# Step 0 of the expert loop on one sample, the most picked experts kept in their columns

## The chip, the cores and the metric

The program runs on one core of a Trainium2 chip. The metric is the device time of one execution in microseconds (us); the smaller, the better. Engines go by the profile's names: PE is the matrix engine (PEld its weight loads), DVE the vector engine, ACT the scalar engine, POOL and SP the two others, of which SP issues most DMAs here.

## What is computed

One denoising step of a two-layer backbone on 256 tokens: 128 context tokens (sample 0) and 128 latent tokens (sample 1), 1024 wide. Layer 0 mixes with a bidirectional RWKV-7 scan (8 heads of 64) beside a convolution module, layer 1 with differential attention. Behind each mixer stands a mixture of experts; it is what the change is about:

```python
g_idx = jnp.argmax(g_logits, axis=-1)                  # one of 4 groups
e_in = e_logits of that group                          # 8 experts in a group
top_v, top_i = lax.top_k(e_in, 2)
gates = one_hot(eid) * g_p * softmax(top_v)            # 2 of 32 experts per token
hid = silu(h @ w_gate[e]) * (h @ w_up[e])              # 1024 -> 256
out = sum over e of (hid * gates[e]) @ w_down[e]       # 256 -> 1024
```

Each token picks 2 of 32 experts, so a layer has 512 picks. An expert's weights are 6144 float32 values in each of 128 partitions, 3 MB.

## The kernel before

**The expert loop.** `EW` holds four experts' weights at a time, one in each of four columns (`NC = 4`), with no second buffer. A step runs up to 32 tokens (`CH = 32`, a chunk) of each of its four experts, so the 128 positions of a step are four chunks of 32. On PE a step is: the gate and up product (L1267, in two halves of 32 records), the gather of the next step's tokens (L1232, a product of the rows `hb` with a selection matrix `sel`), the turning of the gates and of the hidden values (L1280, L1283), the scatter of the step before (L1243), and the down product (L1295). After the last step the last scatter (L1304) closes the sums.

**The loads.** SP issues 12 loads of 1 MB for a step with four new experts: first halves (`gu0`), second halves (`gu1`), and `down`. A load into a column whose expert stays the same is skipped by a flag (`cond=fresh[c]`). Since each column has one buffer, `gu0` of the next step is issued when PE is done with `gu0` of this step (`gu0_done`), and so on for `gu1` and `down`; all twelve go through one queue in order.

**Which experts, in which step.** `first_keys` and `first_ranks` look at sample 0 alone, before sample 1 is normalized, and choose four experts for step 0, whose loads then start early (`early`). Before the change these are the least picked experts of sample 0 that have a pick at all (the key grows with the count, and zero counts get a million added). Step 0 takes the first 32 picks of these four in both samples. The remaining chunks of all experts stand in order of expert number, and column c gets chunks c·steps to (c+1)·steps - 1 of that list, so an expert with several chunks stays in its column for as many steps.

**The order around step 0.** DVE routes sample 1 (`route`), makes the positions and the selection matrix of step 0 for both samples (`choose`), then the table of experts (`meta`, which SP, PE, ACT and DVE wait for), then the positions of the later steps and the gates. PE gathers step 0 after `choose`, and the loop starts behind `meta`. In step 0 the scatter adds zeros.

**The mixer of layer 0.** The scan is solved for 8 units (sample, direction, half of the heads) of four heads each, in seven levels (`LEVELS`): each level squares a triangular 128 x 128 matrix and applies it to 64 right-hand sides. The squaring for the last level is L1011, the last two applications are L1029. PE, DVE and ACT work through a fixed list (`WKV`) in which two units overlap, and the convolution's DVE instructions (L2036) and the conditioning's products (L805) are put in between.

**The mixer of layer 1.** Its input projection runs six column groups for two samples (L1321, 16 records for each). The weights of the first group are loaded early, those of the second and the third by SP at L311, behind the wait for the last norm of layer 0 (`x_new`), the router's weights and the two caches.

Of the kernel before, what the change touches and what calls it, by code (L numbers as in the profile page):

```python
# [19 lines left out]
P = 128  # L20
# [167 lines left out]
def build(nc, a, o):  # L188
# [61 lines left out]
    BK2 = Banks(ps, [6], S("filled_side"), {"dve": S("drained_side")})  # L250
# [92 lines left out]
    LEVELS = 7  # L343
    STEPS = ["gram", "rhs"] + list(range(LEVELS)) + ["out"]
# [47 lines left out]
    for key in WKV:  # L392
# [48 lines left out]
    def plan_moe(l):  # L441
        for h2 in range(2):
            BK.add(("hb", l, 0, h2), "act")
        for h2 in range(2):
            BK.add(("xT", f"e{l}", 1, h2), "act" if h2 == 0 else "dve")
        BK.add(("lg", l, 1), "dve")
        for h2 in range(2):
# [3 lines left out]
        for kind in ("base", "eid"):  # L451
            BK2.add((kind, l), "dve")
# [150 lines left out]
    R_EID, R_F, R_RF, R_F4 = 952, 1004, 1036, 1068  # L603
    R_FLAG, R_D = R_ZERO, R_ZERO + 64
# [24 lines left out]
    def _(sp):  # L629
# [26 lines left out]
        for l in range(2):  # L656
# [18 lines left out]
            with sp.Fori(1, steps) as it:  # L675
# [9 lines left out]
                sp.wait_ge(S(f"down{l}"), it * 2 + 2)  # L685
                for c in range(NC):
                    load("down", *DN, c, expert[c], cond=fresh[c])
            if l == 0:
                sp.wait_ge(S("x_new"), norm_no(0, 1, 1) + 1)
# [3 lines left out]
                for i in range(FIRST_OF_1 + 1, len(chunks)):  # L693
# [10 lines left out]
    def _(pool):  # L704
# [63 lines left out]
        for l in range(2):  # L768
# [4 lines left out]
            pool.wait_ge(S(f"down{l}"), 6)  # L773
# [20 lines left out]
    def _(pe):  # L794
# [201 lines left out]
        def wkv_level(u, j):  # L996
# [6 lines left out]
            else:  # L1003
                BK.wait_drained(pe, ("LX", u, j - 1, 1) if j <= LEVELS - 2 else ("X", u, j - 1))
            if j == LEVELS - 2:
                for a2 in range(2):
                    BK.wait_drained(pe, ("LT", u, j, a2))
                    key = ("LT", u, j + 1, a2)
                    BK.wait_free(pe, key)
                    for i in (2 * a2, 2 * a2 + 1):  # L1010
                        mm = pe.matmul(BK.bank(key)[:, (i % 2) * P:(i % 2 + 1) * P], now[:, i, 0:P], lt[i],  # L1011
                                       start=True, stop=True)
                    mm.then_inc(filled, 1)
# [10 lines left out]
            else:  # L1024
                BK.wait_drained(pe, ("LT", u, j, 1))
                key = ("X", u, j)
                BK.wait_free(pe, key)
                for i in range(4):
                    mm = pe.matmul(BK.bank(key)[:, i * HD:(i + 1) * HD], lt[i], now[:, i, P:P + HD], start=True, stop=True)  # L1029
                mm.then_inc(filled, 1)  # L1030
# [23 lines left out]
        def wkv_out(u):  # L1054
# [5 lines left out]
            for i in range(4):  # L1060
                h = 4 * q + i
                mm = pe.matmul(ps[:, 6 + s, h * HD:(h + 1) * HD], MAT[:, q, i, 1, :], LX[:, q, LEVELS % 2, i, P:P + HD],
# [14 lines left out]
        def wkv_state(u):  # L1077
# [4 lines left out]
            for i in range(4):  # L1082
                fin = finq[:, i % 2, 2 * q + i // 2]
                h, dst = 4 * q + i, BK.bank(key)[0:HD, i * HD:(i + 1) * HD]
                pe.matmul(dst, LX[:, q, LEVELS % 2, i, P:P + HD], fin[:, 0, :], start=True, stop=False)
# [78 lines left out]
        def first_rows(l):  # L1164
# [4 lines left out]
            pe.matmul(bank[:, 32:64], rt_[0:32, R_NB:R_NB + P], ident[0:32, 0:32], start=True, stop=True)  # L1169
            pe.matmul(bank[:, 64:96], rt_[0:32, R_ZERO:R_ZERO + P], ident[0:32, 0:32], start=True, stop=True)\  # L1170
                .then_inc(filled, 1)
# [15 lines left out]
        def moe(l):  # L1187
# [5 lines left out]
            filled_side = S("filled_side")  # L1193
            rows(l, 0)
# [3 lines left out]
            turn_x(l, 1)  # L1198
            warm(6)
            logits(l, 1)  # L1200
            rows(l, 1)
            warm(12)
# [11 lines left out]

            side_free("base")
            pe.wait_ge(S("nchunks"), l + 1)
            bank, nb = side("base"), rt_[0:32, R_NB:R_NB + P]
            pe.matmul(bank[:, 0:32], nb, SU[0:32, 0:32], start=True, stop=True)
# [1375 lines left out]
```

## Time and profile before

| | before |
|---|---|
| median of 3 runs | 944.24 us (942.35 to 951.48) |
| the profiled execution | 949.07 us, span 947.3 us |
| mean granted clock of PE | 0.965 |
| PE busy | 851.7 us (90%) |
| DVE busy | 492.3 us (52%) |
| moved by DMA | 226.85 MB |

The span runs from the first to the last instruction; 1.8 us of the profiled execution lie around it. PE's busy share counts pipelined products and doesn't say that it is at its peak. Runs of this kernel lie up to 1% apart.

### The profile page before, as it was taken

To read this page: it belongs to the slowest core of one execution; us is meant where nothing else is said; L and a number is where in the kernel's file an instruction comes from. 1 tells how busy PE (TensorE), PEld (TensorE's weight loads), DVE (VectorE), ACT (ScalarE), POOL (GpSimd) and SP (SyncE) were. 2 spreads that over 40 slices of the span, in tenths; PEclk is the share of its full clock that TensorE was granted. 3 is DMA by queue.
4 is the path that set the end of the run, shared out by engine and by line. 5 is a ranking of instruction groups with operands and counts; after the bars stand their busy time and mean duration, and the time that the engine had idled before them with its cause. 6 is when DMAs were issued, how large, how long until landed. Compare 5 with 4: busy or idle time off the path is not lost. (4 is left out here: it accounts for less than half of the span.)

```text
span 947.3 us, 14602 instructions
## 1 busy us (share of the span) xinstructions
PE 851.7 (90%) x5328; PEld 523.9 (55%) x5328; DVE 492.3 (52%) x1287; ACT 195.8 (21%) x546; POOL 42.0 (4%) x62
## 2 busy tenths in 40 slices
PE   3899989999999989988899969799889987999993
PEld 1687865777677766573344436344555652544351
DVE  1244689888864674775234326011265771532256
ACT  0125632222211311120011102001462210110110
POOL 1000230000010000000000001000000000000000
PEclk9999999999999989999899979999979998999997
DMA  9931279564454510099989772843200599989961
GB/s 366 417 166 67 89 277 396 206 237 182 181 193 168 202 50 15 18 422 420 401 329 425 285 325 66 349 151 144 104 1 1 213 421 420 378 346 404 423 277 44
DMA packets 29070, 226.85 MB, mean 239 GB/s; under 512 B 4104, under 2 KB 4520, under 8 KB 8032
## 3 DMA queue, kind: packets, MB, share of 16 engines
q1 hardware_dynamic: 25504, 214.57, 56.3%
q0 software_dynamic: 3520, 11.66, 3.7%
q8 instruction: 29, 0.48, 0.2%
q14 instruction: 17, 0.14, 0.0%
HBM read 286.74 MB, written 2.39 MB: 305 GB/s over the span
## 5 line engine op out<-in xcount | busy, mean ns | idle before, releaser
L1267 PE MATMUL ps<-arena 128*32 128x512 f32 x960 | 115.9, 632 | 26.1 <-DMA arena<-in_w_exp 24.0
L1452 ACT ACTIVATE arena<-ps 128x256 f32<-128x256 f32 (+1 forms) x122 | 47.9, 429 | 229.6 <-PE ps L830 135.1
L1267 PEld LDWEIGHTS ps<-arena 128*32 128x32 f32 x960 | 31.6, 115 | 106.8 <-issue 74.6
L1321 PE MATMUL ps<-arena 128*128 128x512 f32 x192 | 84.8, 601 | 5.8 <-issue 5.0
L914 PE MATMUL ps<-arena 128*128 128x256 f32 x368 | 81.6, 380 | 1.9 <-ACT arena L1460 1.9
L914 PEld LDWEIGHTS ps<-arena 128*128 128x128 f32 x368 | 69.0, 189 | 14.5 <-ACT arena L1460 2.1
L1232 PEld LDWEIGHTS ps<-arena 128*128 128x128 f32 x544 | 63.0, 193 | 17.8 <-issue 10.9
L830 PE MATMUL ps<-arena 128*128 128x128 f32 x432 | 62.3, 281 | 9.8 <-DVE arena L2510 4.7
L1232 PE MATMUL ps<-arena 128*128 128x128 f32 x544 | 66.6, 280 | 4.4 <-DVE arena L2326 4.4
L1021 PE MATMUL ps<-arena 128*128 128x192 f32 x320 | 64.5, 348 | 4.8 <-DVE arena L2052 2.4
L2420 DVE TENSOR_SCALAR arena<-arena 128x256 f32<-128x256 f32 x15 | 4.4, 296 | 120.5 <-ACT arena L1669 120.0
L830 PEld LDWEIGHTS ps<-arena 128*128 128x128 f32 x432 | 49.6, 145 | 30.3 <-issue 7.6
L1021 PEld LDWEIGHTS ps<-arena 128*128 128x128 f32 x320 | 54.7, 199 | 20.6 <-issue 12.4
L1321 PEld LDWEIGHTS ps<-arena 128*128 128x128 f32 x192 | 36.7, 193 | 52.6 <-issue 52.6
L805 PE MATMUL ps<-arena 128*32 128x512 f32 x384 | 51.1, 636 | 14.7 <-DMA arena<-in_cst 12.8
L1295 PE MATMUL ps<-arena 128*32 128x512 f32 x480 | 54.6, 595 | 0.0
L1243 PE MATMUL ps<-arena 128*128 128x512 f32 x120 | 54.0, 592 | 0.0
L2036 DVE SCALAR_TENSOR_TENSOR arena<-arena 128x256 f32<-128x256 f32 x120 | 52.4, 481 | 0.0
L2134 DVE COPY arena<-ps 128x256 f32<-128x256 f32 x80 | 33.8, 423 | 27.2 <-PE ps L1021 27.1
L2433 DVE COPY arena<-ps 128x512 f32<-128x512 f32 x15 | 10.4, 694 | 59.4 <-PE ps L1295 59.4
L1669 ACT ACTIVATE arena<-ps 128x256 f32<-128x256 f32 x15 | 5.8, 386 | 153.9 <-PE ps L1267 153.9
L1295 PEld LDWEIGHTS ps<-arena 128*32 128x32 f32 x480 | 13.9, 109 | 38.4 <-issue 38.4
(340 smaller groups left out, 1113.9 us busy)
## 6 DMA issues: line engine op xcount, KB each, us to landing
arena<-in_w_exp SPq DMA_DIRECT2D x180, 1024.0 KB
arena<-in_mod_w SPq DMA_DIRECT2D x24, 2048.0 KB, 7.7
arena<-in_od_in_w SPq DMA_DIRECT2D x6, 2048.0 KB, 11.4
arena<-in_ev_in_w SPq DMA_DIRECT2D x5, 2048.0 KB, 28.7
arena<-in_ev_out_w SPq DMA_DIRECT2D x2, 2048.0 KB, 7.4
arena<-gate_rows POOLq DMA_DIRECT2D x8, 512.0 KB, 6.3
arena<-in_ln POOLq DMA_DIRECT2D x4, 1024.0 KB, 11.0
arena<-in_od_out_w SPq DMA_DIRECT2D x2, 2048.0 KB, 7.9
```

What stands on the lines that cost most here:

```text
L805: mm = pe.matmul(bank[q:q + 32, :], cond[:, k, :], w[:, k, :], start=(k < 4), stop=(k >= 4), skip_group_check=True)
L830: mm = pe.transpose(bank[:, n * P:(n + 1) * P], t, ident)
L914: mm = pe.matmul(bank[:, n * 256:n * 256 + 256], slot(("evin", i // 4))[:, k, (i % 4) * P:(i % 4 + 1) * P], hT[:, k, :], start=(k == 0), s ...
L1021: mm = pe.matmul(BK.bank(key)[:, (i % 2) * 192:(i % 2) * 192 + 192], lt[i], now[:, i, :], start=True, stop=True)
L1232: mm = pe.matmul(ps[:, 4 + k // 4, (k % 4) * P:(k % 4 + 1) * P], hb[:, s, k * P:(k + 1) * P], sel[:, s, :], start=(s == 0), stop=(s == 1))
L1243: mm = pe.matmul(ps[:, 2 * s + half, :], tG[:, s * P:(s + 1) * P], ysb[:, half * 512:(half + 1) * 512], start=False, stop=False, skip_grou ...
L1267: mm = pe.matmul(ps[32 * c:32 * c + 32, 6, :], xg[:, k, 32 * c:32 * c + 32], EW[:, c, k * 512:(k + 1) * 512], start=(k == 0), stop=(k == K ...
L1295: mm = pe.matmul(ps[32 * c:32 * c + 32, 4 + half, :], tH[:, f * P + 32 * c:f * P + 32 * c + 32], w, start=(f == 0), stop=(f == 1), skip_gr ...
L1321: mm = pe.matmul(BK.bank(key), hT[:, k, s * T:(s + 1) * T], slot(("odin", c))[:, k, :], start=(k == 0), stop=(k == KT - 1))
L1452: BK.drained_by(A(out, take(key)[:, 0:n], ACT.Copy), key)
L2036: ins = STT(out, src, w, out, ALU.mult, ALU.add)
L2134: own.inc(V.tensor_copy(new[:, pair, 0:P], src[:, :, 0:P]))
```

## The change

Step 0 is taken out of the loop on every engine ("peeled") and works on sample 0 alone. `first_keys` now ranks by falling count, so that step 0 has the four experts that sample 0 picks most, up to 32 of its picks each. Their further chunks (the rest of sample 0 and all of sample 1) stay in the column of step 0 for the first steps; the chunks of the other experts follow in order of expert number in what is left of the columns. The selection for step 0 is made before sample 1's routing (`first_slots`), its gather goes over sample 0 only, and its gate and up product is issued between the small products that the table of experts needs. On DVE the positions of step 1 and the table of experts come before the gates of step 0. Step 0 has no scatter.

Three other edits ride along. In the scan's last level only the part of the triangular matrix that is not zero is used: a 64 x 64 block squared instead of 128 x 128, and 64 rows updated in place. SP loads the second and third group of layer 1's input weights right after the last scatter's products (`summed`) instead of behind `x_new`. Twelve products that only keep PE busy (`warm(12)`, `warm(6)`) are gone.

```diff
-                for a2 in range(2):
-                    BK.add(("LT", key[1], kind + 1, a2), "act")
+                BK.add(("LT", key[1], kind + 1), "act")
...
-                    sp.wait_ge(S(f"gu{h}_done{l}"), it + 1)
+                    sp.wait_ge(S(f"gu{h}_done{l}"), it)
...
             if l == 0:
+                sp.wait_ge(S("summed"), 2 * NS)
+                load_chunk(sp, FIRST_OF_1 + 1)
+                load_chunk(sp, FIRST_OF_1 + 2)
                 sp.wait_ge(S("x_new"), norm_no(0, 1, 1) + 1)
...
+                for i in range(4):
+                    mm = pe.matmul(BK.bank(key)[early, i * HD:(i + 1) * HD], now[:, i, early], lt[i][:, late],
+                                   start=True, stop=True)
...
+                for i in range(4):
+                    mm = pe.matmul(BK.bank(key)[late, i * HD:(i + 1) * HD], LT[early, q, j % 2, i, 0:HD],
+                                   now[early, i, P:P + HD], start=True, stop=True)
...
+            pe.wait_ge(S("selected_first"), l + 1)
+            for h2 in range(2):
+                key = ("g0", l, h2)
...
+                for n in range(4):
+                    k = 4 * h2 + n
+                    mm = pe.matmul(BK.bank(key)[:, n * P:(n + 1) * P], hb[:, 0, k * P:(k + 1) * P], sel[:, 0, :],
+                                   start=True, stop=True)
...
+            pe.wait_ge(S(f"gu0_loaded{l}"), 64)
+            gate_up(xg, 0)
+            side_free("tot")
+            pe.wait_ge(S("nchunks"), l + 1)
+            pe.matmul(side("tot")[:, 0:1], ones[0:32, :], sc[0:32, 33:34], start=True, stop=True).then_inc(filled_side, 1)
+            gate_up(xg, 1)
+            side_free("base")
+            pe.wait_ge(S("based"), l + 1)
...
+            gate_up(xg, 2)
+            gate_up(xg, 3)
+            side_free("eid")
+            pe.wait_ge(S("ended"), l + 1)
...
+            pe.wait_ge(S(f"gu1_loaded{l}"), 64)
+            for k in range(4, KT):
+                gate_up(xg, k)
...
+            gather(1)
+            BK2.wait_drained(pe, ("eid", l))
+            pe.wait_ge(S(f"gates{l}"), 1)
+            turn(0)
+            down(0)
...
+            with pe.Fori(1, steps) as n:
...
-                own.link(TT(col(35), col(35), cst[0:32, C_COL:C_COL + 1], ALU.add))
+                read(STT(col(35), bank[0:32, 0:1], -32.0, cst[0:32, C_COL:C_COL + 1], ALU.mult, ALU.add), "first")
...
+            own.link(STT(col(34), col(33), sc[0:32, 48:49], col(37), ALU.min, ALU.mult))
...
+            BK.wait_filled(dve, ("g0", l, 1))
+            choose(1, 0)
...
+            sig(V.memset(sc[:, 62:64], 0.0), f"meta{l}")
+            hidden(0)
+            gathered(1)
...
+            gates(0, 3, place)
+            step_end(0)
```

`col(34)` is the number of chunks that an expert of step 0 keeps in its column: its remaining chunks, at most the number of steps.

## Rows read from the trace of the kernel before

**Rows 1.** The page, chain of work that ended last, shares by line.
```profile
DMA arena<-in_w_exp 5%; PE ps L1267 4%; PE ps L1232 2%; PE ps L1295 2%; PE ps L1243 2%; SPq L662 1%; DVE arena L1850 0%; DVE arena L1834 0%; DVE arena L1835 0%; DVE arena L1807 0%; DVE arena L1845 0%; SPq L678 0%; SPq L676 0%; PE ps L1283 0%; PE ps L1280 0%
```
**Rows 2.** DMA queues, 396 to 580 us, then 740 to 940: packets, MB, share.
```profile
q1 hardware_dynamic: 8208, 59.77, 79.6%
...
q1 hardware_dynamic: 9360, 66.59, 81.2%
```
**Rows 3.** Timeline of PE, layer 0's expert loop: start, us, instruction, count, idle before.
```profile
444.68 3.62 PE L1267 MATMUL ps<-arena 128*32 128x512 f32 x32
453.94 5.64 PE L1267 MATMUL ps<-arena 128*32 128x512 f32 x32 [5.64 <-DMA arena<-in_w_exp]
...
511.47 3.65 PE L1267 MATMUL ps<-arena 128*32 128x512 f32 x32 [1.03 <-DMA arena<-in_w_exp]
...
526.15 7.06 PE L1267 MATMUL ps<-arena 128*32 128x512 f32 x64
...
544.24 3.62 PE L1267 MATMUL ps<-arena 128*32 128x512 f32 x32
555.28 6.17 PE L1267 MATMUL ps<-arena 128*32 128x512 f32 x32 [7.42 <-DMA arena<-in_w_exp]
...
572.60 3.70 PE L1304 MATMUL ps<-arena 128*128 128x512 f32 x8
```
**Rows 4.** Timeline of PE, layer 1's expert loop.
```profile
787.88 3.65 PE L1267 MATMUL ps<-arena 128*32 128x512 f32 x32 [0.48 <-DMA arena<-in_w_exp]
797.82 6.07 PE L1267 MATMUL ps<-arena 128*32 128x512 f32 x32 [6.30 <-DMA arena<-in_w_exp]
...
870.48 7.06 PE L1267 MATMUL ps<-arena 128*32 128x512 f32 x64
...
894.24 5.34 PE L1267 MATMUL ps<-arena 128*32 128x512 f32 x32 [2.04 <-DMA arena<-in_w_exp]
...
928.82 3.70 PE L1304 MATMUL ps<-arena 128*128 128x512 f32 x8
```
**Rows 5.** Busy time by stretch, step 1 of layer 0; last three: granted clock, DMA, GB/s.
```profile
445.00:471.00 26.00, 20.36 (x144) 8.66 (x140) 6.98 (x17) 2.36 (x5) 0.00 (x0) 0.87 1.01 422
```
**Rows 6.** Timeline of SP: expert loads of layer 0 (first twelve) and layer 1 (all).
```profile
400.58 7.06 SPq L662 DMA_DIRECT2D arena<-in_w_exp  x12
...
744.29 168.49 SPq L662 DMA_DIRECT2D arena<-in_w_exp  x96
```
**Rows 7.** Timeline of DVE around step 0 of layer 0.
```profile
413.69 0.19 DVE L2244 TENSOR_TENSOR arena<-arena 128x32 f32<-128x32 f32 x1
...
425.36 0.23 DVE L2381 SCALAR_TENSOR_TENSOR arena<-arena 128x64 f32<-128x64 f32 x1
425.62 0.23 DVE L2382 TENSOR_TENSOR arena<-arena 128x64 f32<-128x64 f32 x1
...
434.14 1.75 DVE L2422 RECIPROCAL arena<-arena 128x256 f32<-128x256 f32 x1
```
**Rows 8.** Timeline of PE in the scan.
```profile
195.94 1.16 PE L1011 MATMUL ps<-arena 128*128 128x128 f32 x8
196.94 1.00 PE L1029 MATMUL ps<-arena 128*128 128x64 f32 x8
197.78 0.61 PE L830 MATMUL ps<-arena 128*128 128x128 f32 x4
...
212.41 0.28 PE L1085 MATMUL ps<-arena 128*64 128x64 f32 x2
212.53 0.28 PE L1086 MATMUL ps<-arena 128*64 128x64 f32 x2
```
**Rows 9.** Busy time over the whole scan: PE, PEld, DVE, ACT, POOL, clock, DMA, GB/s.
```profile
142.00:372.00 230.00, 219.72 (x1576) 165.49 (x1576) 169.60 (x447) 48.55 (x140) 13.91 (x26) 0.98 0.49 187
```
**Rows 10.** Timeline of PE and SP, layer 1's input projection.
```profile
605.21 70.52 PE L1321 MATMUL ps<-arena 128*128 128x512 f32 x160 [5.02 <-issue]
...
589.96 44.85 SPq L311 DMA_DIRECT2D arena<-in_od_in_w  x5
```

More of the change, by code:

```diff
@@ L450, in plan_moe @@
             BK.add((kind, l), "dve")
-        for kind in ("base", "eid"):
+        for kind in ("tot", "base", "eid"):
             BK2.add((kind, l), "dve")
@@ L2139, in wkv_level @@
                                  now[:, :, P:P + HD], ALU.add), key)
+            else:
+                key, late = ("X", u, j), halves_of(UNITS[u][1])[1]
+                BK.drained_by(TT(now[late, :, P:P + HD], take(key)[late, 0:256].rearrange("p (i n) -> p i n", i=4),
+                                 now[late, :, P:P + HD], ALU.add), key)
         def finals(z):
@@ new lines, in moe @@
+            later = rv(R_SL, 64, "p (s n) -> p s n", s=NS)
+            pos = take(("pos", l))[:, 0:64].rearrange("p (s n) -> p s n", s=NS)
+            read(TT(later, pos, both(rv(R_TK, 32)), ALU.subtract), "pos")
+            side_read(TS(sc[:, 40:41], side("tot")[:, 0:1], 1.0 / NC, None, ALU.mult), "tot")
+            own.link(TS(rv(R_KV, MAXS), upto(MAXS), sc[:, 40:41], None, ALU.is_lt))
+            own.link(V.tensor_reduce(total, rv(R_KV, MAXS), AX, ALU.add))
+            own.link(STT(col(34), col(33), sc[0:32, 48:49], col(37), ALU.min, ALU.mult))
@@ new lines, in moe @@
+            own.inc(TS(sc[:, 50:51], total, -float(P), float(CH), ALU.mult, ALU.add))
+            own.inc(TS(sc[:, 49:50], total, float(P), None, ALU.mult))
+            own.link(TS(rv(R_TC, 1), total, float(NC), None, ALU.mult))
+            moved = rv(R_T4, 64, "p (s n) -> p s n", s=NS)
+            own.inc(TT(moved, later, both(rv(R_B1, 32)), ALU.add))
+            bank = side("base")
+            own.inc(V.tensor_copy(col(41), bank[0:32, 80:81]))
+            side_read(V.tensor_copy(BS, bank[:, 0:73]), "base")
@@ new lines, in moe @@
+            own.link(TT(rv(R_T4, 64), P2, rv(R_SL, 64), ALU.mult))
+            for pick, v in enumerate((R_T, R_T4)):
+                own.inc(V.tensor_reduce(sc[:, 42 + 2 * pick:44 + 2 * pick], rv(v, 64, "p (s n) -> p s n", s=NS), AX, ALU.add))
+            own.wait()
+            at, chunk, column, lin = sc[:, 42:46], sc[:, 6:10], sc[:, 10:14], rv(R_LIN, 4)
+            over = lambda v, n: v.rearrange("p (t o) -> p t o", o=1).broadcast_to([P, 4, n])
+            under = lambda v, n: v.rearrange("p (o c) -> p o c", o=1).broadcast_to([P, 4, n])
@@ new lines, in moe @@
+            own.link(V.tensor_reduce(lin, ge4, AX, ALU.add))
+            own.link(TT(lin, lin, chunk, ALU.add))
+            own.inc(STT(at, lin, float(P), at, ALU.mult, ALU.add))
+            own.link(TT(ge3, over(lin, 3), under(sc[:, 52:55], 3), ALU.is_ge))
+            own.link(V.tensor_reduce(column, ge3, AX, ALU.add))
+            own.link(STT(at, column, sc[:, 50:51], at, ALU.mult, ALU.add))
+            own.link(STT(at, at, 1.0, other, ALU.add, ALU.mult))
+            own.link(TS(at, at, 1.0, None, ALU.subtract))
```

435 lines of the change are left out of this document (229 added, 206 removed).

## The prediction

> **What bounds the kernel now.** I read the chain that ended last first. Among its shares the expert weights' DMA is the largest single item, and the expert loop's lines on PE (L1267, L1232, L1295, L1243) come right behind it [rows 1]: the loop is bound by PE in some steps and by the loads in others. Which step is which shows in PE's timeline. A step that waits for nothing lasts 544.24 - 526.15 = 18.1 us [rows 3]. Others wait in the middle of the gate and up product: 5.64 us in step 1 of layer 0, 1.03 us in step 4, 7.42 us in step 6 [rows 3], and 6.30 and 2.04 us in steps 1 and 6 of layer 1 [rows 4]. A long wait also costs granted clock: the 32 records after it take 5.3 to 6.2 us instead of 3.62 [rows 3, 4], and over the waiting stretch the mean clock is 0.87, which is a mix of 2.4 and 1.2 GHz [rows 5].
>
> Why those steps? The picks come from the inputs, not from the trace, so I counted them with the reference and followed the kernel's own arithmetic. New experts by step, before: layer 0: 4, 4, 2, 1, 3, 1, 4; layer 1: 4, 4, 2, 1, 3, 2, 3, 2. That is 19 and 21 experts of 3.146 MB, 59.77 and 66.06 MB; the queue moved 59.77 and, with 0.52 MB of output, 66.59 MB [rows 2]. The waits lie exactly at the steps with 4 and 3 loads. With the queue full it moves 422 GB/s [rows 5], which is 2.485 us for a load of 1 MB and 29.8 us for a step with four new experts, against PE's 18.1.
>
> The same count for the changed kernel: the experts of step 0 are 7, 2, 0, 3 (layer 0) and 14, 11, 10, 8 (layer 1), and they keep 4, 1, 2, 1 and 2, 3, 4, 2 chunks. New experts by step: **layer 0: 4, 0, 2, 2, 3, 4, 3; layer 1: 4, 0, 0, 2, 2, 4, 4, 4.** The number of steps stays 7 and 8. The sum falls by one expert a layer, but the loads move from the second step to the last ones, where each step brings only experts with a single chunk.
>
> **The scan, -6 us.** Per unit, four squarings of 128 x 128 start 1.00 us before the next group, 0.25 us each, and four applications 0.84 us, 0.21 each [rows 8]. Products with 64 columns of weights and 64 moving follow each other by 0.12 us in the same stretch [rows 8]. Four of each at 0.12 cost 0.48, so a unit saves 0.52 + 0.36 = 0.88 us and eight units 7.0 us. PE is busy for 219.72 of the 230 us of the scan and DVE for 169.60 [rows 9], so most of it counts; bounds 2 (the next wait, for DVE, takes the rest) and 7, and I take 6. The ACT copy halved, and the DVE addition on half of the partitions, lie beside PE. For the last applications, where the moving width stays 64, the row speaks for a gain, since only the weights' columns shrink. The Trainium skill, "TensorE: Matmul & The Clock Gate", section "Back-to-back issue gap", gives an isolated gap by the moving columns alone; by that rule the applications would gain nothing and the term would be about -4. Its section "LDWEIGHTS (loading the stationary operand)" has the load's time go with the weights' columns, which the 0.21 against 0.12 us bears out.
>
> **Step 0, some 2 us earlier in both layers.** The loads start when they did (the key and the ranks lose and gain one or two DVE instructions of 0.2 us, even; two of three small products go into one). The first scatter of zeros is gone, 3.7 us of PE by its twin L1304 [rows 3], and gate-up starts some ten us sooner, since it needs neither sample 1 nor the table. But the loads and DVE now set the pace. SP issues at 400.58 [rows 6]; twelve loads end near 432, the first four near 414, the second four near 424. Gate-up's first half runs from about 415 to 421 between the small products, its second half from 424 to 428. DVE has, from sample 1's picks at 413.9 [rows 7] to the selection of step 1, about 50 small instructions. A dependent one takes 0.26 us [rows 7], one that waits for nothing about half; with 30 and 20 of them, two turns through PE at 0.7 and 1.1 for the selection it is ready at about 427 to 428. Then come the table (11 instructions, 2.4 us), the hidden values (3 us, of which the reciprocal is 1.75 [rows 7]), a copy of 0.7, five small ones, and the gates 1.5. PE waits for those gates before it turns: near 436 or 437. Two turns, ACT's copy and the down product follow (32 records, 3.6 us as in gate-up [rows 3]), and one loop entry near 1 us: **step 1 starts at 442 instead of 444.68 [rows 3], bounds 440 and 445.** What is queued behind the gates on DVE is the end of step 0, and PE is the one who waits. In layer 1 SP issues at 744.29 [rows 6], 343.7 us later, which gives 785.7; before, step 1 was due 0.48 us ahead of 787.88 [rows 4], at 787.4.
>
> **Layer 0's loop, -1 us.** Step 1 loses its wait: the steps follow at 442, 460.1, 478.2, 496.3. From step 4 on the loads set the time. In rows with one or two loads before, the last gate-up load of a step lands 8.9 to 9.2 us later than the transfers themselves take, counted from the start of the step before: 894.24 - 870.48 - 6 x 2.485 = 8.9 [rows 4], 555.28 - 526.15 - 8 x 2.485 = 9.2 [rows 3]. It is the time in which SP issues the down loads, reads the next flags and gets going. From the start of step 3 the queue then holds gate-up of step 4 (6 MB), down of 4 (3), gate-up (8) and down (4) of 5 and gate-up of 6 (6): 27 MB, 67.1 us. The last of it lands at 478.2 + 9 + 67.1 = 554.3. From such a landing to the last scatter it takes 572.60 - 555.28 = 17.3 us [rows 3], so the loop ends at 571.6 instead of 572.60. POOL's loads for the next norm, 2 MB, fall into steps 2 and 3; they may push this out by up to 3 us, an earlier step 0 draws it in by 2.
>
> **Layer 1's input projection, -5.5 us.** PE waits 5.02 us before the second group [rows 10], whose weights SP asks for at 589.96 [rows 10], behind the caches and beside POOL's loads. The change asks for two groups near 576, when the last scatter is done and the queue is empty; 4 MB take 10 us and are there by 589, ahead of the need at 600. SP is moved past nothing else: the wait for the last norm stands behind these loads. The wait goes, and up to 1 us of low clock with it. The next group's loads have 28 us of products ahead of them, so nothing takes the wait's place; bounds -4 and -6.
>
> **Layer 1's loop, +17 us.** Steps 1 to 4 run without a wait (0, 0, 2 and 2 new experts; two are 6 MB, 14.9 us against 18.1), so step 4 starts at 785.7 + 3 x 18.1 = 840.0. Then gate-up of 5 (8 MB), down (4) and gate-up of 6 (8), down of 6 (4) and gate-up of 7 (8) stand in one queue: 32 MB, 79.5 us. PE releases each buffer before the queue gets to it, so there is no pause: 840.0 + 9 + 79.5 = 928.5, and 17.3 us more to the last scatter, 945.8 instead of 928.82 [rows 4]. Bounds: 12 (landing sooner, step 0 at its early bound, a full queue 2% faster) and 20 (step 0 late, a slower granted clock in the waits). While this runs, the queue idles early in the loop, in steps 0 to 2: the loads that were spread have been put at the end, and one buffer a column leaves no way to fetch ahead.
>
> **The sum.** -6 - 1 - 5.5 + 17 = **+4.5 us**. The profiled execution, 949.07 us with 1.8 us around its span, would take 953.6. It lies 4.8 above the median, which is no part of the change, so I add to the median: 944.24 + 4.5, **949 us**. The terms' bounds give -7 -3 -6 +12 = -4 and -2 +2 -4 +20 = +16; not all will fall on one side.
>
> **The rivals.**
> 1. Waits by a price list, 940 us. Each 4-load step costs only what it costs in isolation before (about 10 us, 7.42 and the slow records [rows 3]), a 3-load step 1.2 to 3.9. Layer 0 then has 15 us of waits instead of 19, layer 1 31 instead of 15: -4 and +16; with step 0's -2.7 and -1.7, the scan and the projection -4 in all. For it: the rows are measured. Against it: in them the queue was empty before, or empty after; three in a row have no such relief.
> 2. Only the bytes count, 913 us. One expert less a layer is 7.5 us of transfers, twice; with step 0 (4.4), the scan and the projection about -31. It needs the loop to be load-bound throughout, and step 5 of layer 0, without a wait [rows 3], says no. It is also what the change looks like if the table of picks were other than I counted.
> 3. Step 0 waits for DVE, 959 us: slower. The chain of small instructions is longer than I have it and step 1 starts 5 us later than 442, in both layers. Since the last steps' loads hang on that start, it counts in full: +10. It decides from about 447 on. For it: 30 links by 0.26 are counted, not seen, and the engines' hand-overs are guesses. Against it: many of them don't wait.
> 4. The scan gains nothing, 955 us: DVE, 74% busy over the scan [rows 9], takes over as the bound wherever PE is freed. By the page's rule on moving columns a third of the term would be missing, 951 us.
>
> **How the numbers follow.** What can't be told from no change here is about 1%, 9.4 us. Chances: forecast 0.56; rival 1 0.14; rival 2 0.07; rival 3 0.13; rival 4 0.10. Faster by over 1% (under 934.8) is rival 2 and a little of rival 1, 0.10. Slower by over 1% (over 953.7) is rival 3, most of 4 and the forecast's upper part, 0.28. The rest, 0.62, is within. The range takes in rival 1 and the greater part of 3 and 4: 937 to 959.
>
> **What would show it.** In PE's timeline of the changed kernel: no wait in step 1 of either loop; waits of about 3 and 5 us in both halves of gate-up in steps 6 and 7 of layer 1, which last near 30 us each; the full queue from step 4 on and an empty one in step 2; step 1 near 442 less the scan's gain. In the projection no wait after the first group. DMA moves 6.3 MB less. Wrong would be: other counts of new experts by step, steps 5 to 7 near 18 us, or step 1 more than 4 us away.

## The result and the profile after

The changed kernel takes 959.2 us (median of 4 runs, 955.64 to 961.78) against 945.12 of before in the same runs: **ratio 1.0124, 95% interval 1.0091 to 1.0157**. The two medians alone lie 14.1 us apart, which that interval takes in. A later series gave 1.0116 (1.0085 to 1.0147). So it is slower by 11 to 12 us. Both intervals exclude no change, and both reach a little below 1%. The forecast was 949, +4.5, with "within 1%" the likeliest. The ratio times the 944.24 that it started from is 955.9, near the upper end of the range of 937 to 959. The profiled execution took 961.78 us, its span 960.0 against 947.3: +12.7.

I read four places of the trace of after: the first expert load of each layer and the last scatter of each (L1347). They cut the span into scan, loop, projections and attention, loop. In the changed kernel gate-up is L1213, the gather L1224, the turns L1231 and L1234, the scatter L1337, the down product L1246, the expert loads L670, and layer 1's input projection L1364. First SP's timeline: the first loads, and between them the two groups of input weights.

```profile
400.56 2.64 SPq L670 DMA_DIRECT2D arena<-in_w_exp  x5
...
577.25 0.81 SPq L311 DMA_DIRECT2D arena<-in_od_in_w  x2
...
737.79 34.73 SPq L670 DMA_DIRECT2D arena<-in_w_exp  x20
```

The loads of layer 0 begin when they did [rows 6]; of the scan's 6 us nothing is seen here. From the last scatter of layer 0 to layer 1's first load it took 744.29 - 572.60 = 171.7 us [rows 3, 6]; now 737.79 - 573.52 = 164.3. The weights are asked for 12.7 us sooner [rows 10], and PE's timeline has no wait for them any more:

```profile
584.71 7.12 PE L1364 MATMUL ps<-arena 128*128 128x512 f32 x16
...
594.00 46.25 PE L1364 MATMUL ps<-arena 128*128 128x512 f32 x107 [0.63 <-ACT arena L1503]
```

PE's timeline of layer 0, after (columns as in rows 3):

```profile
423.95 5.34 PE L1213 MATMUL ps<-arena 128*32 128x512 f32 x32 [3.02 <-DMA arena<-in_w_exp]
...
436.42 0.41 PE L1231 MATMUL ps<-arena 128*128 128x128 f32 x2 [3.36 <-DVE arena L2418]
...
437.53 5.34 PE L1246 MATMUL ps<-arena 128*32 128x512 f32 x32 [0.47 <-ACT arena L1717]
...
442.68 7.07 PE L1213 MATMUL ps<-arena 128*32 128x512 f32 x64
...
479.97 3.65 PE L1213 MATMUL ps<-arena 128*32 128x512 f32 x32 [0.92 <-DMA arena<-in_w_exp]
484.95 3.65 PE L1213 MATMUL ps<-arena 128*32 128x512 f32 x32 [1.33 <-DMA arena<-in_w_exp]
...
504.84 3.65 PE L1213 MATMUL ps<-arena 128*32 128x512 f32 x32 [1.59 <-DMA arena<-in_w_exp]
...
532.17 6.05 PE L1213 MATMUL ps<-arena 128*32 128x512 f32 x32 [4.60 <-DMA arena<-in_w_exp]
...
557.03 5.34 PE L1213 MATMUL ps<-arena 128*32 128x512 f32 x32 [3.83 <-DMA arena<-in_w_exp]
...
573.52 3.70 PE L1347 MATMUL ps<-arena 128*128 128x512 f32 x8
```

Step 1 starts at 442.68 instead of 444.68 and has lost its wait of 5.64 us [rows 3]. PE stands still for 3.36 us ahead of it, for the gates that DVE makes (L2418), and the down product behind that wait takes 5.34 us for 32 records. Step 3 now waits 0.92 and 1.33 us, step 4 1.59, and the steps after it wait longer: from step 3 on every step waits for loads. The last scatter is 0.9 us later than before. Layer 1:

```profile
780.76 7.05 PE L1213 MATMUL ps<-arena 128*32 128x512 f32 x64
...
835.04 7.06 PE L1213 MATMUL ps<-arena 128*32 128x512 f32 x64
...
854.40 3.65 PE L1213 MATMUL ps<-arena 128*32 128x512 f32 x32 [1.09 <-DMA arena<-in_w_exp]
864.35 5.51 PE L1213 MATMUL ps<-arena 128*32 128x512 f32 x32 [6.30 <-DMA arena<-in_w_exp]
...
884.23 5.34 PE L1213 MATMUL ps<-arena 128*32 128x512 f32 x32 [3.15 <-DMA arena<-in_w_exp]
894.16 5.96 PE L1213 MATMUL ps<-arena 128*32 128x512 f32 x32 [4.60 <-DMA arena<-in_w_exp]
...
914.04 3.65 PE L1213 MATMUL ps<-arena 128*32 128x512 f32 x32 [2.70 <-DMA arena<-in_w_exp]
923.98 6.41 PE L1213 MATMUL ps<-arena 128*32 128x512 f32 x32 [6.29 <-DMA arena<-in_w_exp]
...
941.53 3.70 PE L1347 MATMUL ps<-arena 128*128 128x512 f32 x8
```

Steps 1 to 4 run at 18.1 us without a wait. Then both halves of gate-up wait in each of the last three steps, which take 27.8, 30.3 and 30.2 us (from the moment PE is ready, 853.31, 881.08 and 911.34, to the next such moment or the last scatter). The stretches of busy time say the same from the queue's side. The three lines are the loads of layer 1's step 0, the end of step 0 with the start of step 1, and the last steps; the last three columns are granted clock, DMA share, GB/s:

```profile
738.00:768.00 30.00, 25.40 (x190) 16.04 (x190) 22.42 (x109) 6.99 (x19) 0.00 (x0) 0.89 0.99 402
768.00:792.00 24.00, 20.16 (x158) 10.25 (x158) 11.63 (x30) 2.85 (x6) 0.00 (x0) 0.86 0.06 24
840.00:930.00 90.00, 65.88 (x440) 26.59 (x432) 20.74 (x48) 7.08 (x15) 0.00 (x0) 0.87 1.01 421
```

The queue is full, then nearly empty, then full for 90 us, at the 422 GB/s of [rows 5], while PE is busy for 65.88 of them. The chain that ended last has more of the experts' DMA too, but not as the shares by line, 5% [rows 1] and 18%, seem to say. These are the shares by engine on the page of before and on that of after, and by line on that of after:

```profile
PE 10%; DMA 5%; SPq 2%; DVE 2%; issue 1%; DVEq 0%
...
PE 63%; DMA 20%; DVE 9%; SPq 4%; issue 3%; ACT 2%; DVEq 0%; ACTq 0%
DMA arena<-in_w_exp 18%; PE ps L1364 9%; PE ps L925 8%; PE ps L1213 8%; PE ps L1032 6%; PE ps L816 4%; PE ps L1246 3%; PE ps L1224 3%; PE ps L841 3%; SPq L670 2%; DMA arena<-in_vec 2%; PE ps L1337 2%; PE ps L867 2%; PE ps L1438 1%; DVE arena L2166 1%
```

Before, the shares sum to 20%: the chain could be followed back only to 762 us, into layer 1's loop. After, it covers the whole span. From 762 us on the experts' DMA has 48.5 us of it before (21.01 + 13.44 + 14.08, in steps 1, 4 and 6 of layer 1) and 63.0 after (19.20 + 22.12 + 21.67, in steps 5 to 7).

From first load to last scatter, layer 1 went from 184.53 to 203.74 us. So in this pair of executions: scan 0.0, layer 0's loop +0.9, the stretch to layer 1's loads -7.4, layer 1's loop +19.2, sum +12.7.

### The profile page after: what moved, and what is told of

Its sections match the earlier page's. It is cut to its first block, busy times and chain, and to the rows that moved or that the text cites. A ratio compares the mean times of both kernels' runs of the same rounds, so it can differ in the third digit from the quotient of the medians.

```text
span 960.0 us, 14309 instructions
## 1 busy us (share of the span) xinstructions
PE 846.6 (88%) x5212; PEld 504.3 (53%) x5212; DVE 492.3 (51%) x1321; ACT 193.5 (20%) x540; POOL 41.9 (4%) x62
## 2 busy tenths in 40 slices
DMA packets 28208, 220.58 MB, mean 230 GB/s; under 512 B 4008, under 2 KB 4424, under 8 KB 7936
## 3 DMA queue, kind: packets, MB, share of 16 engines
q1 hardware_dynamic: 24640, 208.28, 54.1%
## 4 chain that ended last, share of the span: by engine, by line
PE 63%; DMA 20%; DVE 9%; SPq 4%; issue 3%; ACT 2%; DVEq 0%; ACTq 0%
DMA arena<-in_w_exp 18%; PE ps L1364 9%; PE ps L925 8%; PE ps L1213 8%; PE ps L1032 6%; PE ps L816 4%; PE ps L1246 3%; PE ps L1224 3%; PE ps L841 3%; SPq L670 2%; DMA arena<-in_vec 2%; PE ps L1337 2%; PE ps L867 2%; PE ps L1438 1%; DVE arena L2166 1%
## 5 line engine op out<-in xcount | busy, mean ns | idle before, releaser
L1213 PE MATMUL ps<-arena 128*32 128x512 f32 x960 | 128.0, 682 | 44.4 <-DMA arena<-in_w_exp 44.2
L1213 PEld LDWEIGHTS ps<-arena 128*32 128x32 f32 x960 | 32.0, 122 | 130.6 <-issue 73.7
L1495 ACT ACTIVATE arena<-ps 128x256 f32<-128x256 f32 (+1 forms) x110 | 43.8, 442 | 212.2 <-PE ps L841 133.3
L1364 PE MATMUL ps<-arena 128*128 128x512 f32 x192 | 83.0, 592 | 0.8 <-ACT arena L1503 0.6
L925 PEld LDWEIGHTS ps<-arena 128*128 128x128 f32 x368 | 69.0, 189 | 14.5 <-ACT arena L1503 2.1
L841 PE MATMUL ps<-arena 128*128 128x128 f32 x432 | 62.4, 281 | 11.8 <-DVE arena L2623 4.7
L841 PEld LDWEIGHTS ps<-arena 128*128 128x128 f32 x432 | 49.5, 144 | 33.2 <-issue 8.4
L816 PE MATMUL ps<-arena 128*32 128x512 f32 x384 | 51.1, 636 | 15.0 <-DMA arena<-in_cst 12.9
L1032 PEld LDWEIGHTS ps<-arena 128*128 128x128 f32 x320 | 53.6, 196 | 18.5 <-issue 10.6
L1224 PEld LDWEIGHTS ps<-arena 128*128 128x128 f32 x480 | 54.7, 191 | 12.9 <-issue 12.9
L1364 PEld LDWEIGHTS ps<-arena 128*128 128x128 f32 x192 | 36.1, 189 | 46.4 <-issue 46.4
L1246 PE MATMUL ps<-arena 128*32 128x512 f32 x480 | 58.4, 629 | 0.9 <-ACT arena L1717 0.9
L1224 PE MATMUL ps<-arena 128*128 128x128 f32 x480 | 57.6, 278 | 0.0
L1337 PE MATMUL ps<-arena 128*128 128x512 f32 x104 | 46.8, 592 | 0.0
L1246 PEld LDWEIGHTS ps<-arena 128*32 128x32 f32 x480 | 14.6, 114 | 41.6 <-issue 40.0
```

The source lines that it names most:

```text
L816: mm = pe.matmul(bank[q:q + 32, :], cond[:, k, :], w[:, k, :], start=(k < 4), stop=(k >= 4), skip_group_check=True)
L841: mm = pe.transpose(bank[:, n * P:(n + 1) * P], t, ident)
L925: mm = pe.matmul(bank[:, n * 256:n * 256 + 256], slot(("evin", i // 4))[:, k, (i % 4) * P:(i % 4 + 1) * P], hT[:, k, :], start=(k == 0), s ...
L1032: mm = pe.matmul(BK.bank(key)[:, (i % 2) * 192:(i % 2) * 192 + 192], lt[i], now[:, i, :], start=True, stop=True)
L1213: mm = pe.matmul(ps[32 * c:32 * c + 32, 6, :], xs[:, k, 32 * c:32 * c + 32], EW[:, c, k * 512:(k + 1) * 512], start=(k == 0), stop=(k == K ...
L1224: mm = pe.matmul(ps[:, 4 + k // 4, (k % 4) * P:(k % 4 + 1) * P], hb[:, s, k * P:(k + 1) * P], sel[:, s, :], start=(s == 0), stop=(s == 1))
```

## The experiments

Ten kernels were run, in three groups, each group beside runs of before on the same chip (before: 947.41, 947.14 and 946.78 us). Differences in us are ratios times 947; a difference between two of the runs is uncertain by some 4 us. In the expectations VectorE is DVE, TensorE is PE and GpSimd is POOL.

**1. The early input weights alone.** Before, with this edit alone:

```diff
+                sp.wait_ge(S("summed"), 2 * NS)
+                load_chunk(sp, FIRST_OF_1 + 1)
+                load_chunk(sp, FIRST_OF_1 + 2)
...
-                for i in range(FIRST_OF_1 + 1, len(chunks)):
+                for i in range(FIRST_OF_1 + 3, len(chunks)):
```

> The kernel before, with one edit of the change: the second and third group of layer 1's input weights are asked for right after the last scatter's products. From the changed kernel's trace, where the stretch from the last scatter of layer 0 to layer 1's first expert load is 7.4 us shorter, the forecast is a gain of 7.4 us here too (6 to 8), with no wait between the first and the second group. Rival: the gain belongs to the other edits (the later caches, fewer loads in the way), and the wait moves to a later group: a gain of 2 to 4 us.

Measured: 942.02 us, ratio 0.9946 (0.9916 to 0.9976), -5.1, where 7.4 was expected; the interval takes in both, and the rival's 2 to 4 as well. The rival's sign isn't there: in this trace PE runs the projection from 591.33 on without a wait for weights, and the stretch from layer 0's last scatter to layer 1's first load is 734.38 - 570.85 = 163.5 us, 8.2 shorter than before. The term of -5.5 holds without the new loop.

**2. The scan alone.** Before, with the edits of the last level (a squaring of one 64 x 64 block, an update of 64 rows) alone; their lines stand in the diff of the change.

> The kernel before, with the scan's edit alone. In the changed kernel's trace the squarings take 0.61 us instead of 0.98 for four and the last applications 0.60 instead of 0.84, 4.9 us in all for eight units, yet layer 0's first expert load is issued at the same time as before; stretches at half the granted clock stand where the gain goes. Theory A, the low clock takes it: a gain of 1 to 3 us, first expert load at 398 to 400, and more time at half clock inside the scan than the 5 us lost in the kernel before. Theory B, the low clock was chance in that one trace: a gain of 4 to 5 us. Theory C, DVE is the next bound: no gain, and PE's waits for DVE in the scan grow by some 5 us while the clock stays up.

Measured: 941.71 us, ratio 0.9945 (0.9919 to 0.9972), -5.2. In the timed runs the scan gains what was forecast, though the first pair of traces shows nothing. Theory C falls, and theory A's sign, more clock lost than before, is missing; that leaves theory B, though the interval reaches into A's 1 to 3 us. PE's timeline of after has the shorter groups (in rows 8 the squarings and the applications take 1.00 and 0.84 us to the next group; here 196.62 - 196.01 = 0.61 and 200.55 - 199.95 = 0.60):

```profile
196.01 0.68 PE L1022 MATMUL ps<-arena 128*64 128x64 f32 x8
196.62 1.10 PE L1039 MATMUL ps<-arena 128*128 128x64 f32 x8
...
199.95 0.68 PE L1046 MATMUL ps<-arena 64*64 64x64 f32 x8
200.55 1.10 PE L1066 MATMUL ps<-arena 128*128 128x64 f32 x8
```

That is 0.63 us a unit and 5.0 for eight, not 0.88 and 7.0: the four products of a group follow each other by 0.15 us (0.61 / 4), not by the 0.12 of [rows 8] that was put in. The last applications gain 0.24 us a group of it, with the same 64 moving columns. By the isolated gap of the Trainium skill, "TensorE: Matmul & The Clock Gate", section "Back-to-back issue gap", which goes by the moving columns alone, they would gain nothing; the trace differs, and the measurement decides. The same section of the Trainium skill has the spacing in a stream of products set by the weight load as well, and with that the trace agrees: the weights went from 128 columns to 64. What hid the gain in the first pair is in part the granted clock. Busy time of after in three stretches of the scan (PE's busy time comes first behind the comma, the granted clock third from the end):

```profile
246.00:252.00 6.00, 6.00 (x32) 5.30 (x34) 3.64 (x13) 1.32 (x6) 0.00 (x0) 0.72 0.06 18
...
338.00:350.00 12.00, 11.90 (x49) 9.40 (x49) 9.37 (x15) 1.34 (x4) 0.14 (x1) 0.57 0.00 0
...
368.00:374.00 6.00, 5.94 (x22) 3.57 (x21) 3.50 (x9) 0.42 (x2) 0.00 (x0) 0.72 0.00 0
```

The same three of the scan alone:

```profile
246.00:252.00 6.00, 6.00 (x41) 5.06 (x44) 3.72 (x13) 0.98 (x4) 0.32 (x1) 1.00 0.36 146
...
338.00:350.00 12.00, 11.14 (x65) 9.10 (x66) 11.07 (x19) 1.26 (x4) 0.54 (x1) 0.86 0.06 14
...
368.00:374.00 6.00, 6.00 (x15) 2.65 (x14) 5.13 (x12) 0.41 (x2) 0.53 (x1) 1.00 0.04 14
```

Over 100 to 400, in stretches of 2 us, I added up the length times what is missing of the full clock: after loses 8.5 us there, the scan alone 1.7, before 5.1. The 3.4 us between after and before are the greater part of the 5.0 that the first pair doesn't show; the rest stays open. The scan alone has its first load at 396.46, 4.1 us sooner than before, of which 3.4 are clock. So at an equal loss of clock the traces show less than the timed runs.

**3. Both, with before's expert loop.** The changed kernel with its loop (and the table and key that belong to it) taken back; what is left of the change is experiments 1 and 2 together. The products that only keep PE busy are back with it (`warm(12)` and `warm(6)`, 18 in each layer); no run puts them back alone.

> The changed kernel with its expert loop taken back: the kernel before with the scan's edit and the early input weights. If the new loop is what makes the change slower, this one is faster than both: the two gains add up to 8 to 11 us, 935 to 937 us. The difference to the changed kernel is then the price of the new loop, some 22 us. Rival: the edits get in each other's way, and it stands within 3 us of the kernel before.

Measured: 938.61 us, ratio 0.9906 (0.9876 to 0.9937), -8.9. That is in the 8 to 11 us that were expected, and it is faster than both kernels. Against this version the new loop costs 1.0116 / 0.9906, which is 2.1% or 20 us.

**4. Fewer bytes in the loop.** The changed kernel with smaller down loads in the loop, 256 of 2048 values a partition:

```diff
-                    load("down", *DN, c, expert[c], cond=fresh[c])
+                    load("down", DN[0], DN[0] + 256, c, expert[c], cond=fresh[c])
```

> The changed kernel, with the down loads inside the loop cut to 256 of 2048 values per partition (the down products of the later steps then run on what was there; output is not the reference's). No product, wait or order changes, only the bytes. If the full queue sets the last steps' time, a step with four new experts needs 8.5 MB, 21 us, instead of 12 MB, 30 us: layer 0's loop ends about 12 us and layer 1's about 14 us earlier, 933 us in all (928 to 940), and the three last steps of layer 1 sum to about 74 us instead of 92. Rival: the steps are long for PE's own waits and low clock after them; then the time stays within 4 us of the changed kernel's 959.

Measured: 928.01 us (two runs), ratio 0.9794 (0.9729 to 0.9859), some 30 us below the changed kernel, where 26 were expected. PE's timeline, layer 1:

```profile
845.85 6.34 PE L1213 MATMUL ps<-arena 128*32 128x512 f32 x32 [6.28 <-DMA arena<-in_w_exp]
...
867.26 3.65 PE L1213 MATMUL ps<-arena 128*32 128x512 f32 x32 [0.41 <-DMA arena<-in_w_exp]
...
891.95 5.49 PE L1213 MATMUL ps<-arena 128*32 128x512 f32 x32 [6.33 <-DMA arena<-in_w_exp]
...
908.58 3.70 PE L1347 MATMUL ps<-arena 128*128 128x512 f32 x8
```

The work on PE is the same, and layer 1's loop falls from 203.74 to 908.58 - 721.18 = 187.4 us, layer 0's from 172.96 to 557.71 - 398.12 = 159.6. The number of loads is the same too: the queue moves 48.24 MB in layer 1's loop, which is 4 experts whole and 16 with the smaller down load. The last three steps sum to 72.6 us (expected 74; after 88.2), so they are set by bytes in the queue, as forecast, and the rival falls. But they are not 21 us each: they take 27.3, 18.7 and 26.6, and steps 5 and 7 keep a wait of 6.3 us before the second half of gate-up. That is as long as its four loads of 1 MB take, less the first half on PE: 4 x 2.485 - 3.62 = 6.3.

**5. Nothing held.** Step 0 peeled, on sample 0 and the most picked experts, but none keeps its column:

```diff
-            own.link(STT(col(34), col(33), sc[0:32, 48:49], col(37), ALU.min, ALU.mult))
+            own.link(TS(col(34), col(37), 0.0, None, ALU.mult))
```

> The changed kernel with the count of held chunks set to 0 for every picked expert, so that step 0 stays peeled, on sample 0 alone and on the four most picked experts, and the table and the order stay, but no expert keeps its column. By the picks the loads per step become 4, 4, 1, 4, 3, 4, 3 in layer 0 (23 experts, after: 18) and 4, 4, 3, 3, 2, 4, 3, 3 in layer 1 (26, after: 20). Theory A (the time of a loop is set step by step by its loads, 2.49 us per 1 MB, and the empty steps in front save little of what they could): the bytes of the empty steps come back in the middle of the loops; layer 0 about +22, layer 1 about +11, together 33 +- 6: 992 us. Theory B (all that counts is how many experts stand in the last three or four steps, and the early steps are free): layer 0 has 14 instead of 12 there, layer 1 12 instead of 14, so about 0 in sum: 955 to 965. Theory C (holding is what makes the new loop slow, by crowding the loads at its end, so that without it the loop is no slower than before's): 940 to 950.

Measured: 994.17 us, ratio 1.0505 (1.0462 to 1.0549), some 36 us above the changed kernel. PE's timeline, the last scatter of each layer:

```profile
593.89 3.70 PE L1347 MATMUL ps<-arena 128*128 128x512 f32 x8
...
972.67 3.70 PE L1347 MATMUL ps<-arena 128*128 128x512 f32 x8
```

The queue of the expert loads moved 242.89 MB instead of 208.28: 11 experts of 3.146 MB, as counted. Theory A holds in size and place, and theories B and C fall: layer 0's loop takes 593.89 - 398.48 = 195.4 us (+22), layer 1's 972.67 - 758.83 = 213.8 (+12 by the repeat in experiment 8). The held columns are what makes the peeled loop bearable; they are not its fault.

**6. The gates early.** The changed kernel with DVE's block for step 0's gates ahead of step 0's hidden values:

```diff
+            dve.wait_ge(S("route_exp"), 4 * l + 4)
+            own.link(V.reciprocal(two(22), two(20)))
...
+            gates(0, 3, place)
             hidden(0)
             gathered(1)
-            dve.wait_ge(S("route_exp"), 4 * l + 4)
-            own.link(V.reciprocal(two(22), two(20)))
...
-            gates(0, 3, place)
             step_end(0)
```

> The changed kernel with the five small operations and step 0's gates put ahead of step 0's hidden values on VectorE; in the changed kernel they come behind it, and TensorE waits 3.36 us for them (436.42). VectorE stands idle 1.68 us ahead of the hidden values, the block takes 2.6 us, so the hidden values come about 1 us later and the turn some 2.6 us sooner. Theory A (step 1's start moves every later step with it, since the loads of the last steps are issued from the steps before them): step 1 starts 2.6 us sooner in each layer and all of it is kept to the end: -5 us (4 to 6), ratio to the changed kernel 0.995. Rival: the loads at the end of the loop form one queue that the earlier start doesn't move, or VectorE's hidden values, later by 1 us, take the place of the gates: 0 to -2 us.

Measured: 949.09 us, ratio 1.0021 (0.9993 to 1.0049): 9 us faster than the changed kernel, nearly twice what theory A gave. PE's timeline, layer 0 and the end of layer 1:

```profile
433.11 0.38 PE L1231 MATMUL ps<-arena 128*128 128x128 f32 x2
...
434.72 3.64 PE L1246 MATMUL ps<-arena 128*32 128x512 f32 x32 [0.48 <-ACT arena L1717]
438.18 5.77 PE L1213 MATMUL ps<-arena 128*32 128x512 f32 x52
...
932.07 3.70 PE L1347 MATMUL ps<-arena 128*128 128x512 f32 x8
```

The wait is gone. Counted from the first load the down product starts 3.0 us sooner (434.72 - 400.80 against 437.53 - 400.56), and it takes 3.64 us instead of 5.34: the granted clock during it is 1.00 instead of 0.67, a mix of 2.4 and 1.2 GHz. Counted from the first load, step 1 starts 438.18 - 400.80 = 37.4 us later instead of 42.1, in layer 1 38.2 instead of 43.0: 4.7 and 4.8 sooner. All of it reaches the end: the loops last 168.3 and 198.0 us, 4.9 and 5.0 less than the mean of the new loop below, and the timed runs give 9 us in two layers. The mechanism was right, its price was not.

**7. POOL's norm loads earlier.** The changed kernel, with these loads released by step 0 instead of step 1:

```diff
-            pool.wait_ge(S(f"down{l}"), 4)
+            pool.wait_ge(S(f"down{l}"), 2)
```

> The changed kernel with GpSimd's loads for the next norm (2 x 0.5 MB and 1 MB) released by step 0's down projection in place of step 1's. There the DMA engines are empty (433 to 442 us). Theory A (step 3's two waits in layer 0, 0.92 and 1.33 us, come from these 2 MB, which stand in front of step 3's experts): both waits vanish, and with them 2.2 us of layer 0; nothing in layer 1, where step 3 has no wait: -2 us. Rival (the bytes push the loads of a later step all the same, or step 2 now waits): 0, with waits in step 2 or 4 in place of step 3's.

Measured: 958.82 us, ratio 1.0090 (1.0057 to 1.0123), which can't be told from the changed kernel in the same runs. PE's timeline, layer 0:

```profile
479.37 7.06 PE L1213 MATMUL ps<-arena 128*32 128x512 f32 x64
...
503.44 3.65 PE L1213 MATMUL ps<-arena 128*32 128x512 f32 x32 [2.36 <-DMA arena<-in_w_exp]
...
555.61 6.26 PE L1213 MATMUL ps<-arena 128*32 128x512 f32 x32 [3.80 <-DMA arena<-in_w_exp]
...
573.01 3.70 PE L1347 MATMUL ps<-arena 128*128 128x512 f32 x8
```

Step 3's waits are gone, so they were the bytes of POOL's loads. But step 4 now waits 2.36 us instead of 1.59, which is the rival's sign. The last wait ends 555.61 - 401.05 = 154.6 us after the first load instead of 557.03 - 400.56 = 156.5. But the 32 records behind it ran 0.9 us longer at a lower clock, and 1 us is left: half of theory A, and too little to see in the time.

**8. The changed kernel again.** No edit.

> The changed kernel as it is, for another profiled execution beside the others of this call. Theory A (the stretches of low granted clock ahead of 400 us fall by chance and cost 2 to 9 us, and the scan's edit gains some 2.5 us of the profiled time at an equal share of them): the first expert load of layer 0 is issued between 396 and 401, sooner than 400.56 where less clock is lost than the 8.5 us of the first profile, and the loops repeat theirs, 173 us in layer 0 and 203.7 in layer 1 from that load to the last scatter, within 0.5 us. Rival (the other edits push the low stretches of this kernel, so that the scan gains nothing in it): the stretches and 400.5 repeat. In the timed runs 959 +- 3 us.

Measured: 958.52 us, ratio 1.0116 (1.0085 to 1.0147). The profiled execution loses 5.1 us of clock between 100 and 400, not all of it where the first one did (columns as in experiment 2):

```profile
246.00:254.00 8.00, 8.00 (x44) 6.80 (x48) 5.22 (x17) 1.80 (x7) 0.27 (x1) 0.79 0.27 112
302.00:308.00 6.00, 6.00 (x27) 5.71 (x28) 1.90 (x7) 0.56 (x2) 0.00 (x0) 0.72 0.40 169
338.00:350.00 12.00, 9.66 (x56) 7.86 (x56) 11.27 (x18) 1.60 (x5) 0.00 (x0) 0.86 0.00 0
```

Its first load is issued at 399.92; layer 0's loop repeats within 0.2 us (172.83), layer 1's only within 1.8 (201.91), with shorter waits in front of the last steps. The low stretches are not wholly tied to the kernel, as theory A had it. But at before's own loss of clock, 5.1 us, the first load is only 0.7 us sooner than before's 400.58.

**9. The old scan in the changed kernel.** Experiment 2 undone in the changed kernel.

> The changed kernel with the scan taken back to the old one (full squarings and full last applications); all else stays. Theory A (the forecast's term): 6 us slower than the changed kernel, 964.5. Theory B (first expert loads of the profiled executions that lost the same 5.1 us of clock: 398.1, 398.5 and 399.9 with the new scan, 400.6 and 400.6 with the old): some 2 us slower, 960.5. Theory C (nothing in this kernel): 958.5. Where the three lie within the interval, the profile's first load, taken at its lost clock, decides between B and C: 400.6 or above for B.

Measured: 964.9 us, ratio 1.0179 (1.0155 to 1.0202), against 1.0116 of the changed kernel: +6, theory A by the time. By the profile the first load is at 403.01 with 8.5 us of clock lost; four kernels with the new scan and the same loss have 400.56 to 401.10. So of the 6 us the profiled executions show 1.9 to 2.5 ahead of the loop, theory B's size, and theory C falls. Where the rest lies is open: this execution is also longer behind the loop of layer 0 (167.3 us against 164.3), where the kernels don't differ, and the timed runs here had a lower granted clock, 0.951 in the mean against 0.956 in experiment 8.

**10. The late weights in the changed kernel.** Experiment 1 undone in the changed kernel.

> The changed kernel with layer 1's second and third group of input weights loaded where they were before (behind the norm, the router and the caches). Theory A (forecast: the wait of 5 us comes back and little else): 5.5 us slower, 964. Theory B (profile of the changed kernel: 7.4 us between the last scatter of layer 0 and the first expert load of layer 1, 1.9 of them granted clock that the wait would cost): 7.4 us slower, 966, and that stretch back at 171.7 us. Rival (the loads are late only by chance in the one execution, or something else takes the wait's place): 958.5 to 961.

Measured: 965.13 us, ratio 1.0179 (1.0155 to 1.0203), +6; the stretch from layer 0's last scatter to layer 1's first load is back at 744.66 - 574.13 = 170.5 us, and so is a wait of PE before the second group:

```profile
605.30 35.04 PE L1361 MATMUL ps<-arena 128*128 128x512 f32 x77 [3.57 <-issue]
```

Forecast and theory B both lie within the interval; the rival falls. Over all twelve profiled executions that stretch is 170.5 to 171.7 us with the late weights and 163.5 to 167.5 with the early ones.

## Why the prediction came out as it did

| term | forecast | first pair of traces | singled out by the runs |
|---|---|---|---|
| scan | -6 | 0.0 | -5.2 alone, -6 in the changed kernel |
| input weights | -5.5 | -7.4 | -5.1 alone, -6 in the changed kernel |
| these two together | -11.5 | -7.4 | -8.9 |
| layer 0's loop | -1 | +0.9 | +2.8 |
| layer 1's loop | +17 | +19.2 | +18.1 |
| sum | +4.5 | +12.7 | +11 to +12 |

The loops' last column comes from the profiled executions with one loop or the other unchanged, first load to last scatter. Old loop, in before and experiments 1 to 3: 172.02, 170.21, 169.70, 169.56 us in layer 0, 184.53, 185.21, 184.67, 184.98 in layer 1. New loop, in the changed kernel and experiments 8 to 10: 172.96, 172.83, 174.02, 173.03, and 203.74, 201.91, 204.47, 201.76. The means differ by 2.8 and 18.1, together 20.9, and the timed runs give the new loop 20.

- **What bounds the loop: right.** The shares that the text began with [rows 1] cover only the last 20% of the span and say nothing of layer 0; the timelines carry the reading. The count of new experts stands by its sums and by where the waits lie: the moved bytes fell by 226.85 - 220.58 = 6.3 MB as forecast, and rose by 11 experts in experiment 5. The waits lie in the steps with 3 and 4 loads, behind an empty stretch of the queue, and in step 3 of layer 0 beside POOL's bytes. Experiments 4 and 5 moved the loops by the bytes that they took and gave.
- **Layer 1's loop: right in mechanism and nearly in size.** Step 1 was due 41.4 us after the first load and came after 43.0; steps 6 and 7 were to last near 30 us each, with waits in both halves, and do (30.3 and 30.2).
- **Layer 0's loop: the term that was mis-sized.** "-1" measured +2.8. Two things add up. The new loop ends 173.2 us (mean) after its first load, not 171.0: step 1 starts 0.7 us later than 442, and POOL's 2 MB, which the text set beside the sum as "up to 3 us", cost 1.9 at the last landing (experiment 7). And the old loop was taken from one execution, whose 172.02 us lie 1.8 to 2.5 above the same loop in experiments 1 to 3.
- **Scan and input weights: each right; whether they add is open.** One by one each measured 5 to 6 us, together 8.9 (6.0 to 11.7). That is 2.6 us less than the text's 11.5 and 1.4 less than the two alone, and the interval takes in both. In the scan's working the spacing was off: 5.0 us of products saved, not 7.0. The timed gain is near that; the profiled one, at an equal loss of clock, is smaller, and no run says why.
- **Step 0: the time was right, in part by luck.** PE waits for the gates until 436.42 ("near 436 or 437") and step 1 starts at 442.68 ("442"). But the down product that the text put at 3.6 us took 5.34, and the loop entry that it put near 1 us isn't seen (437.53 + 5.34 = 442.87): the two errors cancel. What the order on DVE costs, the wait and the slow products behind it, had no price in the text; by experiment 6 it is 9 us in two layers.
- **The base.** 944.24, the median of three runs, is 2.5 to 3.2 below the medians of 11 to 28 later runs of before. Of the 10 us between 949 and 959.2 these are some 3; the terms have the rest.

The chances put 0.62 on "within 1%" and 0.28 on "slower". The two loops' 4 to 5 us carried it over that bound, with the scan and weights' 2.6, as far as these are more than noise.

The rivals: 1 (a price list per waiting step) had some 28 us for a step with four loads, and layer 1 comes near it: the first of the three takes 27.8, the two that follow a full queue 30.3 and 30.2. It falls in layer 0, where it had the loop 4 us shorter and the runs have it 2.8 longer, with waits in step 3 that have no price in it. 2 (only bytes count) falls, since fewer bytes came with more time. 3 (step 0 late, by DVE) gave nearly the measured time, but from another cause: step 1 started 0.7 us late in layer 0 and 1.6 in layer 1, not 5. Its rule, that each us of that start counts in full, is shown by experiment 6. 4 (the scan gains nothing) looked right in the first pair of traces; the timed runs of experiments 2 and 9 refute it.

## What to carry to other kernels

With one buffer for each column, a load can't be fetched ahead, so it matters in which step a load falls and not only how many there are: steps with 0, 0, 2, 2, 4, 4, 4 new experts cost 18 us more than 4, 2, 1, 3, 2, 3, 2, though they move one expert less. That the spread does it is argued from the waits and from experiments 4 and 5; no run changed the spread alone. Where later loads are issued from earlier steps, every us of the first step counted in full here, so look there for an engine's instructions that stand in the wrong order; a wait of 3.4 us cost 4.8, since PE came back at the lower clock. And take no term of a few us from one pair of traces: do the edit alone, and undo it alone, in timed runs.

## What the runs showed of the hardware that was not expected

- In the scan PE's granted clock falls for some us at a time though PE is busy throughout (0.72 with 6.00 of 6.00 us busy at 246 to 252, 0.57 with 11.90 of 12.00 at 338 to 350, after: mixes of 2.4 and 1.2 GHz). Ahead of the first of these PE had been busy at the full clock since 237.74; ahead of the second it had waited 1.92 us for DVE, ending at 337.34. The stretches differ from execution to execution of the same kernel; summed as above they cost 8.5 and 5.1 us in two executions of the changed kernel, and 1.7 in the scan alone.
- Behind a wait of 3.36 us for DVE in step 0, 32 records of the down product took 5.34 us at a granted clock of 0.67; without the wait 3.64 at 1.00.
- Products with 64 by 64 weights and 64 moving columns follow each other at 0.15 us; with 128 by 128 weights and the same 64 moving columns at 0.21 (0.84 us for four [rows 8]).
